# An expert's u and v rows side by side, fetched by one gather into sixteen buffers

## What was changed

The host concatenates `u` and `v` by expert into one table with rows of 8 KB. One gather fetches both halves of a row into one of 16 slots of 8 KB per partition; VectorE's dot product reads (and overwrites) the first half, TensorE reads the second half, and the slot is free when TensorE has used it (`p_row_used`). Slots 0 to 8 lie in memory that is free when the first indices are there; slots 9 to 15 lie in the weight ring, in the sub-keys and in the query buffers, so the gather of row 9 (`SOON`) waits until the ring and the last scores are done. Some small tiles move to make room, the loop of chunks on TensorE is unrolled, and ScalarE now waits for TensorE before it overwrites a diagonal buffer.

```diff
 T_REV, T_W1 = 28, 64
 
 M_CHUNK0 = 12
+SLOTS, SOON = 16, 9
 
 
 C_BADA, C_GPM, C_GOM, C_GPF, C_GOF, C_CB, C_LG, C_LB, C_CW = 0, 48, 56, 64, 72, 80, 88, 96, 104
...
         adaw = arena[:, 4:12, :]
         adaw0 = ring[:, :, :]
         w1 = arena[:, 4:12, :].rearrange("p a b -> p (a b)").rearrange("p (l n) -> p l n", n=HID)
-        urow = arena[:, 4:12, :]
 
         x = sb("x", [P, TT, D])
         hT = sb("hT", [P, DT, SEQ])
...
         kcA, kcB, vcAB = (sc[:, 1024 * i:1024 * i + 1024] for i in range(3))
         attn = xs
         ssb = sc[:, :].rearrange("p (t m k) -> p t m k", t=TT, k=NK)
-        S_ = sb("S", [P, 2 * 2 * SEQ])
-        S = S_[:, :].rearrange("p (u b t) -> p u b t", u=2, b=2)
-        revsb = S_[0:HEADS, 0:512]
-        wide = S_[:, :].rearrange("p (j t) -> p j t", j=DT)
+        pair = sb("pair", [P, 2 * D])
+        S_ = pair[:, 0:D]
+        S = S_.rearrange("p (u b t) -> p u b t", u=2, b=2)
+        revsb = pair[0:HEADS, 0:512]
+        wide = S_.rearrange("p (j t) -> p j t", j=DT)
         junk = sc[:, 0:1024]
-        PT = sb("PT", [P, 2, 512])
-        tmp = PT[:, :, :].rearrange("p a b -> p (a b)")
+        tmp = pair[:, D:2 * D]
+        PT = tmp.rearrange("p (a b) -> p a b", a=2)
         scaled = [tmp, sc[:, 1024:2048]]
-        PcT = sb("PcT", [P, 512])
-        htok = PcT[0:NCG, :].rearrange("p (u n) -> p u n", u=2)
-
-        vrows = [arena[:, s, :] for s in range(4)] + [S_[:, :], tmp, kT_[:, 2 * PH * NK:2 * PH * NK + D],
-                                                         qf[:, 12 * SEQ:16 * SEQ]]
+        spare = sb("spare", [P, 2 * D])
+        PcT = spare[:, 0:512]
+        htok = spare[0:NCG, 0:512].rearrange("p (u n) -> p u n", u=2)
+        tbc = spare[:, 512:512 + TT * HEADS * NCMP].rearrange("p (t h n) -> p t h n", t=TT, h=HEADS)
+        otmp = spare[:, 1024:1024 + 2 * 6 * DV].rearrange("p (a n) -> p a n", a=2)
+
+        rowat = [arena[:, 2 * i:2 * i + 2, :].rearrange("p a b -> p (a b)") for i in range(6)]
+        rowat += [hT[:, :, :].rearrange("p a b -> p (a b)"), pair[:, :], spare[:, :]]
+        rowat += [ring[:, 2 * i:2 * i + 2, :].rearrange("p a b -> p (a b)") for i in range(4)]
+        rowat += [kT_[:, 0:2 * D], qf[:, 0:2 * D], qf[:, 2 * D:4 * D]]
         cols = sb("cols", [P, NCOLS])
         mod = sb("mod", [P, 48])
         modst = sb("modst", [P, 8])
...
         hidv = sb("hidv", [P, 2, 64])
         kcT = sb("kcT", [DQK, NCG])
         vcv = sb("vcv", [NCMP, GROUPS * DV])
-        tbc = sb("tbc", [P, TT, HEADS, NCMP])
         Sc = sb("Sc", [P, REP, NCMP])
         nmc = sb("nmc", [P, REP])
         nm = sb("nm", [P, 2, 2])
         Z = sb("Z", [P, 2, REP, 3])
         rz = sb("rz", [P, REP, 3])
         coef = sb("coef", [P, REP, 3])
-        otmp = sb("otmp", [P, 2, 2 * 3 * DV])
         ident = sb("ident", [P, P])
         ones = sb("ones", [P, P])
         iota16 = sb("iota16", [P, TOPK])
...
             sem(n) for n in ("v_cs", "v_csub", "v_st", "v_mx", "v_coef", "v_o", "v_at", "v_m", "v_row", "v_x2",
                              "v_h2"))
         v_idx, v_wsub, v_cf, v_out = sem("v_idx"), sem("v_wsub"), sem("v_cf"), sem("v_out")
-        u_in = [sem(f"u_in{i}") for i in range(CH)]
-        v_in = [sem(f"v_in{i}") for i in range(CH)]
-        u_free, v_free = sem("u_free"), sem("v_free")
+        row_in = [sem(f"row_in{i}") for i in range(SLOTS)]
+        v_dot, p_row_used = sem("v_dot"), sem("p_row_used")
         o_done = sem("o_done")
 
         rev_dram = nc.dram_tensor("rev_scratch", (HEADS, COPIES, REV), F32).ap()
...
 
             g.wait_ge(v_st, NU)
             g.wait_ge(v_m, DT)
-            for c in range(TT * CPT):
-                if c % SEG == 0:
-                    g.wait_ge(v_idx, c // SEG + 1)
-                for e in range(CH):
-                    g.wait_ge(u_free, c * CH + (e + 1))
-                    nc.gpsimd.indirect_dma_start(
-                        out=urow[:, e, :], out_offset=None, in_=a["peer_u"],
-                        in_offset=bass.IndirectOffsetOnAxis(ap=idx[:, c, e:e + 1], axis=0),
-                    ).then_inc(u_in[e], 16)
-                for e in range(CH):
-                    g.wait_ge(v_free, c * CH + (e + 1))
-                    nc.gpsimd.indirect_dma_start(
-                        out=vrows[e], out_offset=None, in_=a["peer_v"],
-                        in_offset=bass.IndirectOffsetOnAxis(ap=idx[:, c, e:e + 1], axis=0),
-                    ).then_inc(v_in[e], 16)
+            for n in range(TT * NE):
+                c, e = divmod(n, CH)
+                if n % (SEG * CH) == 0:
+                    g.wait_ge(v_idx, n // (SEG * CH) + 1)
+                if n == SOON:
+                    g.wait_ge(ring_used, TILES)
+                    g.wait_ge(p_sc, 2 * PH)
+                if n >= SLOTS:
+                    g.wait_ge(p_row_used, n - SLOTS + 1)
+                nc.gpsimd.indirect_dma_start(
+                    out=rowat[n % SLOTS], out_offset=None, in_=a["peer_uv"],
+                    in_offset=bass.IndirectOffsetOnAxis(ap=idx[:, c, e:e + 1], axis=0),
+                ).then_inc(row_in[n % SLOTS], 16)
 
 
         @block.tensor
         def _(pe):
             mm = nc.tensor.matmul
-            pe.sem_inc(v_free, CH)
 
 
             pe.wait_ge(g_const, 4)
...
                 if j % 2:
                     last.then_inc(p_h2T, 1)
 
-            def expert_chunk(t, b, c, first=False):
-                for s in range(CH):
-                    pe.wait_ge(v_in[s], c * 16 + 16)
-                    pe.wait_ge(a_dg, c * CH + (s + 1))
+            def expert_chunk(c):
+                t, i = divmod(c, CPT)
+                for e in range(CH):
+                    n = c * CH + e
+                    pe.wait_ge(row_in[n % SLOTS], 16 * (n // SLOTS + 1))
+                    pe.wait_ge(a_dg, n + 1)
                     for hf in range(2):
-                        last = mm(pb[:, 4 + 2 * t + hf, :], diag[:, b, s, :], vrows[s][:, hf * 512:(hf + 1) * 512],
-                                  start=(first and s == 0), stop=False, skip_group_check=True)
-                    last.then_inc(v_free, 1)
+                        last = mm(pb[:, 4 + 2 * t + hf, :], diag[:, c % 2, e, :],
+                                  rowat[n % SLOTS][:, D + hf * 512:D + (hf + 1) * 512],
+                                  start=(i == 0 and e == 0), stop=False, skip_group_check=True)
+                    last.then_inc(p_row_used, 1)
 
 
             pe.wait_ge(a_h2T, 4)
...
                 if m >= 1 and m != 2:
                     subkey_scores(m - 1)
                 if m == M_CHUNK0:
-                    expert_chunk(0, 0, 0, first=True)
-
-            for t in range(TT):
-                for b in range(2):
-                    if t or b:
-                        expert_chunk(t, b, CPT * t + b, first=(b == 0))
-                with pe.Fori(1, CPT // 2) as i:
-                    for b in range(2):
-                        expert_chunk(t, b, i * 2 + (CPT * t + b))
+                    expert_chunk(0)
+
+            for c in range(1, TT * CPT):
+                expert_chunk(c)
 
 
         @block.scalar
...
                 fn(wgt[:, SEG * k:SEG * (k + 1), :], wgt[:, SEG * k:SEG * (k + 1), :], ACT.Exp).then_inc(a_wexp, 1)
 
             def coefficients(c, b):
-                act.wait_ge(u_free, c * CH + 2 * CH)
+                act.wait_ge(v_dot, (c + 1) * CH)
                 fn(gl[:, b, :], dot[:, b, :], ACT.Gelu_apprx_tanh).then_inc(a_gl, 1)
                 act.wait_ge(v_cf, c + 1)
-
+                if c >= 2:
+                    act.wait_ge(p_row_used, (c - 1) * CH)
                 for s in range(CH):
                     fn(diag[:, b, s, :], ident[:, :], ACT.Copy, scale=cf[:, b, s:s + 1]).then_inc(a_dg, 1)
 
...
                     if k or b:
                         coefficients(SEG * k + b, b)
             for t in range(TT):
-                act.wait_ge(v_free, CH + NE * (t + 1))
+                act.wait_ge(p_row_used, NE * (t + 1))
                 fn(junk, pb[:, 4 + 2 * t:6 + 2 * t, :].rearrange("p a b -> p (a b)"), ACT.Square,
                    accum_out=ss[:, 6 + t:7 + t]).then_inc(a_ss, 1)
                 act.wait_ge(a_ss, 3 * TT + t + 1)
...
         def _(dve):
             V_ = nc.vector
             ch = Chain(dve, v_chain)
-            dve.sem_inc(u_free, CH)
 
             def ada_part(i, landed, n, w=adaw):
                 for s in range(8):
...
                 for b in range(SEG):
                     c = SEG * k + b
                     for s in range(CH):
-                        dve.wait_ge(u_in[s], c * 16 + 16)
-                        V_.tensor_tensor_reduce(out=urow[:, s, :], in0=urow[:, s, :], in1=h2[:, t, :], scale=1.0,
+                        n = c * CH + s
+                        u = rowat[n % SLOTS][:, 0:D]
+                        dve.wait_ge(row_in[n % SLOTS], 16 * (n // SLOTS + 1))
+                        V_.tensor_tensor_reduce(out=u, in0=u, in1=h2[:, t, :], scale=1.0,
```

(4 more changed lines are left out.)

## What the kernel has to compute

```python
def peer_ffn(h, w_q, sub_keys, u, v):
    ...
    q = (hf @ w_q).reshape(T, PEER_HEADS, 2, PEER_DQ // 2)
    s = jnp.einsum('thcd,hckd->thck', q, sub_keys).astype(jnp.float32)
    s1, i1 = lax.top_k(s[:, :, 0], PEER_TOPK)
    s2, i2 = lax.top_k(s[:, :, 1], PEER_TOPK)
    ...
    def token_block(args):
        hc, ec, wc = args
        act = jax.nn.gelu(jnp.einsum('cd,ced->ce', hc, u[ec]))
        coef = (act.astype(jnp.float32) * wc).astype(hc.dtype)
        return jnp.einsum('ce,ced->cd', coef, v[ec])
```

## Baseline

| | |
|---|---|
| time, median of 3 runs | 1233.59 us |
| profiled execution, its own time | 1228.18 us |
| its span in the profile | 1226.4 us |
| TensorE matmul busy | 1030.5 us (84%) |
| VectorE busy | 727.6 us (59%) |
| GpSimd busy | 513.1 us (42%) |
| bytes moved | 366.00 MB, mean 298 GB/s |
| queue of the gathers | 273.71 MB in 74656 packets |
| gathers, issue to landing (median) | 7.5 to 7.7 us |

### One profiled run, no edit

How to read it: one execution, slowest core, us unless ns; L and a number is a source line. 1 busy time by engine, 2 the same in 40 slices (tenths; PEclk the granted TensorE clock), 3 DMA queues, 4 the chain that set the end, 5 groups by cost and what they waited for, 6 DMA issues and landing times.

```text
span 1226.4 us, 11416 instructions
## 1 busy us (share of the span) xinstructions
PE 1030.5 (84%) x3530; PEld 642.9 (52%) x3530; DVE 727.6 (59%) x1726; ACT 256.3 (21%) x674; POOL 513.1 (42%) x535
## 2 busy tenths in 40 slices
PE   1999999999999999699787878777878686868786
PEld 1888888888766784586333333332323232323232
DVE  6389893222267520473585677667766776586544
ACT  1111111113155500322312121212121212121102
POOL 0000000001000000066577777777777777777771
PEclk9999999999999999899997878888889999899899
DMA  9986484793800133189699999999999999999994
GB/s 369 329 294 189 168 280 155 271 360 91 187 1 1 35 129 129 52 331 382 231 388 390 412 412 411 410 412 396 413 411 412 412 412 412 412 412 412 413 412 191
DMA packets 100689, 366.00 MB, mean 298 GB/s; under 512 B 11515, under 2 KB 12155, under 8 KB 100380
## 3 DMA queue, kind: packets, MB, share of 16 engines
q0 software_dynamic: 74656, 273.71, 57.3%
q1 hardware_dynamic: 21372, 74.90, 17.6%
q10 hardware_dynamic: 4608, 16.78, 3.6%
HBM read 363.77 MB, written 1.57 MB: 298 GB/s over the span
## 4 chain that ended last, share of the span: by engine, by line
PE 55%; POOL 20%; DMA 8%; issue 7%; DVE 7%; ACT 2%; SPq 0%; DVEq 0%; POOLq 0%; ACTq 0%
PE pb L388 27%; PE pb L605 15%; POOL arena L354 10%; DMA arena<-in_peer_u,idx 6%; PE pb L412 3%; POOL arena L360 3%; DVE arena L1132 2%; PE pb L533 2%; POOL S L360 2%; POOL PT L360 2%; POOL kT L360 1%; POOL qT L360 1%; PE pb L505 1%; PE pb L432 1%; DMA ring<-in_w_ada 1%
## 5 line engine op out<-in xcount | busy, mean ns | idle before, releaser
L1132 DVE CUSTOM_DVE_ANT_0 arena<-arena,sig 128x1024 f32<-128x1024 f32 x256 | 312.1, 1225 | 184.5 <-DMA arena<-in_peer_u,idx 175.6
L605 PE MATMUL pb<-arena,sig 128*128 128x512 f32 x512 | 285.9, 722 | 142.2 <-ACT sig L796 137.6
L354 POOL DMA_INDIRECT arena<-in_peer_u,idx x256 | 248.2, 969 | 185.5 <-DVE idx L1101 107.7
L605 PEld LDWEIGHTS pb<-arena,sig 128*128 128x128 f32 x512 | 116.3, 234 | 310.4 <-ACT sig L796 156.1
L388 PE MATMUL pb<-hT,ring 128*128 128x256 f32 x1152 | 251.5, 381 | 7.2 <-DVE hT L861 6.5
L388 PEld LDWEIGHTS pb<-hT,ring 128*128 128x128 f32 x1152 | 220.2, 191 | 38.8 <-issue 6.9
L360 POOL DMA_INDIRECT arena<-in_peer_v,idx x128 | 128.5, 1004 | 51.6 <-issue 29.0
L337 POOL DMA_DIRECT2D arena<-in_w1v x1 | 0.7, 732 | 280.9 <-PE pb L432 280.9
L885 DVE SCALAR_TENSOR_TENSOR y<-arena,cols,y x240 | 95.2, 472 | 0.0
L792 ACT ACTIVATE gl<-dot 128x8 f32<-128x8 f32 x32 | 6.7, 209 | 415.9 <-DVE dot L1132 415.9
L840 DVE CUSTOM_DVE_ANT_0 arena<-arena,sc 128x1024 f32<-128x1024 f32 x40 | 47.3, 1221 | 66.6 <-DMA arena<-in_w_ada 66.3
(11 more groups left out here) (198 smaller groups left out, 1063.1 us busy)
## 6 DMA issues: line engine op xcount, KB each, us to landing
ring<-in_w_stream SPq DMA_DIRECT2D x112, 512.0 KB, 4.4
arena<-in_w_ada ACTq DMA_DIRECT2D x32, 512.0 KB, 4.8
ring<-in_w_ada SPq DMA_DIRECT2D x8, 512.0 KB, 10.2
arena<-in_w_ada SPq DMA_DIRECT2D x8, 512.0 KB, 15.3
arena<-in_w1k SPq DMA_DIRECT2D x8, 512.0 KB, 7.5
arena<-in_peer_u,idx POOLq DMA_INDIRECT x256, 7.6
arena<-in_w1v POOLq DMA_DIRECT2D x1, 2048.0 KB, 8.2
arena<-rev_scratch POOLq DMA_DIRECT2D x8, 256.0 KB, 10.6
```

What stands on the lines that cost most here:

```text
L354: nc.gpsimd.indirect_dma_start(out=urow[:, e, :], out_offset=None, in_=a["peer_u"], in_offset=bass.IndirectOffsetOnAxis(ap=idx[:, c, e:e + ...
L605: last = mm(pb[:, 4 + 2 * t + hf, :], diag[:, b, s, :], vrows[s][:, hf * 512:(hf + 1) * 512], start=(first and s == 0), stop=False, skip_g ...
L1132: V_.tensor_tensor_reduce(out=urow[:, s, :], in0=urow[:, s, :], in1=h2[:, t, :], scale=1.0, scalar=0.0, op0=ALU.mult, op1=ALU.add, accum_o ...
```

## A guess before measuring

Transfers bound the kernel from about 530 us: 585.5 + 3 to the first landing + 247 x 2.43 = 1189, then a 25 us end, a span of 1214 against 1226.4, 12 less. Predicted time 1222 us, range 1208 to 1248.

## Measured

Change in run time: +0.71%.

| | before | after |
|---|---|---|
| time, median of 23 runs | 1230.85 us (1224.4 to 1238.38) | 1238.88 us (1234.61 to 1244.84) |
| span of the profiled execution | 1226.4 us | 1240.1 us |
| GpSimd busy | 513.1 us (42%) | 304.6 us (25%) |
| packets in the gathers' queue | 74656 | 37792 |

The ratio of after to before is 1.0071, 95% interval 1.0053 to 1.0088: about 8 us slower. The two profiled executions differ by 13.7 us; the changed one was already 6.6 us late when it issued its first gather (533.62 us against 526.99).

What follows compares the result with a forecast made beforehand.

Steps and rivals of the forecast that it cites:

- The gathers bound this part of the kernel: From about 530 us on, transfers of u and v rows set the pace: 412 GB/s, 2.55 us per pair of gathers.
- A wider piece moves faster: In the gathers, 8 KB pieces pay a fixed cost of some 14 ns half as often: 431 GB/s, 2.43 us a row.
- Only nine rows before the last scores: Only nine slots fill before the last scores leave TensorE at 585.5 us; the other 247 rows come after.
- A longer end: After the last row lands, its dot product, the coefficients, the whole last TensorE chunk and what follows take 25 us.
- A late first chunk, up to 4 us: Chunk 0's u rows share the queue with v rows ahead of the stream's last tiles, which could add up to 4 us.
- The way to the other side: If 8 KB rows move no faster per byte, 2.55 us each, last landing 1218, about 1250 us; chance of slower 0.25.

## Afterwards

### Why the prediction was wrong

The forecast was 12 us less and the kernel takes 8 us more. The main cause of the measured slowdown is a hole in the transfers before the last scores. From 530 us on the kernel is bound by its gathers; the changed one may fill nine slots, then stops until TensorE has done the last scores, and its DMA engines do nothing for some 29 us (share 0.00 from 570 to 590 us), where the kernel before was idle for some 6. With only the next seven rows moved into slots that the first chunk frees earlier, the kernel took 1222.63 us in place of 1238.88, a ratio to before of 0.9933 (0.9906 to 0.996): that alone turns the change into a gain. The forecast knew of the hole and counted on faster rows to make up for it. That is the step that failed: 2.43 us a row were forecast and 2.51 measured.

Point by point:

- *The gathers bound this part of the kernel.* Right. The DMA share stayed at 1.01 and the time followed the filling of the hole. GpSimd was near its limit too: in the kernel before it had hardly a pause (157 gathers of 0.97 us and 0.30 us of issue make 199 of 200 us). But 16 or more packets were under way for 99.7% of that time, so its issues left the DMA engines hardly a gap.
- *A wider piece moves faster.* Right in kind, wrong in size, and this is the step that failed: 431 GB/s and 2.43 us a row were forecast. The forecast took 418 GB/s for a DMA share of 1, from two windows of 1 us of a single 2 MB load, and multiplied it by 1.03, the share that the 4 KB rows had. The 418 held: the steady stretch gave 423 GB/s at a share of 1.01, 419 for a share of 1. The 1.03 did not: what a share has above 1 is packets that overlap, and with half as many packets there was less of it (more than 16 packets were under way for 34% of the time with 4 KB pieces and for 19% with 8 KB). At 423 GB/s a row is 2.48 us, 11 us more over 247 rows. The forecast also had no term for a DMA engine that falls behind: from about 594 to 1215.1 us 247 rows came, 2.51 us each, and most of what that has above 2.48 is one engine that finished 6.3 us behind the median one. 247 x (2.51 - 2.43) = 20 us, as much as the way from 12 us less to 8 us more.

  Piece by piece, 4 KB took 159 ns on a DMA engine, where the forecast had 164, and 8 KB took 311 (medians). So one wide piece saves 7 ns against two narrow ones, half of the 14 that the forecast had. The Trainium skill, "DMA: Bandwidth & Descriptors", section "Why small descriptors are slow (HBM only)", gives a fixed cost of about 3 cycles in each packet beside one cycle for 32 bytes; an estimate by that page is 259 cycles for 8 KB against 2 x 131 for 4 KB, 1.2% faster. The traces have 423 against 412, 2.7%: more than the page, less than the forecast's 4.6%.
- *Against narrow pieces the wider one still earns its place.* With 4 KB gathers in the same sixteen slots, behind the same wait, the kernel took 1259.27 us, 20 us more, at 412 GB/s. The two rates make 16 of the 20 over 247 rows. That run also let each dot product wait for both halves in another order, so the rest need not be the width.
- *Only nine rows before the last scores.* Right, and it was in the sum: the tenth row was issued when the scores ended (592.94 us). The sum counted on the faster rows to pay for it, and they did not.
- *A longer end.* Right: 25 us forecast, 25 us measured (last landing 1215.1, end 1240.1). Fetching the last eight rows as u halves and then v halves took 1233.94 us, 5 us less and not the 7 to 9 that were expected, since the last two chunks then follow each other on TensorE without a pause (30.4 us). The interval of that run overlaps that of the changed kernel, so 5 us is its median and not a sure figure.
- *A late first chunk, up to 4 us.* It did not come: TensorE went from the scores into the first chunk at 565.99 us without a wait.
- *The way to the other side: rows no faster per byte, 1250 us.* It named the right term. The measured 1238.88 us lies between it and the forecast.

The profiled execution ends 26 us behind the forecast span of 1214: 20 us by the rows' pace, and 6.7 us because the last scores ended at 592.2 us and not at 585.5. That second part differs from one execution to the next. TensorE's granted clock was 0.90 and 0.78 of full speed from 410 to 430 us (means of stretches at its two levels), where the kernel before had 1.00 and 0.83. The kernel with only the last eight rows altered, the same up to there, had 1.00 and 0.83 too and issued its first gather at 526.85 us, against 526.99 before the change and 533.62 in the profile after. Whether the change makes the late start more frequent is not shown.

With the seven rows early and the last eight fetched as halves, in one kernel, it took 1219.2 us, 20 us less than the changed kernel and 0.9898 (0.9868 to 0.9928) of the kernel before. The order of the slots alone gave 16 of the 20.

### What to carry to other kernels

Where transfers bound a stage, look for the windows in which they stand still: time lost there comes back only if something other than the transfers sets the pace later on. A ring that is filled in strict order stops at its first slot that is not free, even if others are, so put the slots that come free early ahead of those that come free late. A gain per piece is to be read from a long steady stretch, with the slowest DMA engine in mind, and not from a few microseconds of one load. And a busy share above 1 is overlap and not speed: the one measured with small pieces does not hold for large ones.

### What the runs showed of the hardware

- Two gathers of 4 KB with the same indices, one right after the other, gave 361 to 374 GB/s at a share of 0.97 to 0.99, from one table or from two; with eight of the one kind and then eight of the other it was 412 at 1.03. What slows them is open: GpSimd's gathers took 1.10 to 1.15 us each on average there, against 0.97 us, and filled its time, and one piece in 24 to 26 took over 200 ns in place of the usual 159. Which of the two follows from the other is not shown. In both slow runs neighbouring gathers also wrote neighbouring halves of one slot and counted on one semaphore, and no run took these apart.
- A piece of 4, 8 and 16 KB took 159, 311 and 611 ns on a DMA engine (medians): 150 ns for each 4 KB and 9 to 11 ns for each piece, whatever its size.
- An indirect gather of 128 rows mostly cost GpSimd 0.94 us and 0.30 us of issue, at 4 KB as at 8 KB. Wider rows need half as many, and GpSimd's work fell from 513.1 to 304.6 us. The transfers, which set the pace before and after, gained nothing by that.
- One DMA engine ran about 1% behind most of the others and was 6.3 us behind the median one after 247 rows; the next slowest was 2.7 us behind. The Trainium skill, "DMA: Bandwidth & Descriptors", section "Latency and other measured facts", says that engines 7 and 15 are usually slower than the rest in traces, and takes the likely cause for particular to transfers that GpSimd issues; the trace agrees that one or two lag, and does not tell which.
